# First stage of a hybrid layer rebuilt: modulation in column tiles, products between them, a filter made as sum and difference

## The chip, the cores and the metric

One core of one Trainium2 chip. The metric is the device time of one execution in microseconds (us). The engines are TensorE (PE; its weight loads PEld), VectorE (DVE), ScalarE (ACT), GpSimd (POOL) and SyncE (SP), which here only issues transfers.

## What is computed

One layer over 1024 latent and 256 context tokens of 1024 values, in fp32. Cut to what the change touches:

```python
mod = silu_c @ w_mod[l] + b_mod[l]              # w_mod is 1024 x 6144: shift, scale, gate, twice
mod_c = silu_cc @ w_mod[l] + b_mod[l]
hx = modulate(rms_norm(x, norm1_g[l]), sh1, sc1)
q = apply_axial_rope(rms_norm((hx @ w_q)..., q_norm_g[l]), cos, sin)     # k, v alike
# the filter of the long convolution
h = jnp.sin(fr * (z @ w1 + b1)); h = jnp.sin(fr * (h @ w2 + b2)); h = h @ w3
h = h * jnp.exp(-t * jnp.abs(deltas))
h_fwd, h_bwd = h[:, :HYENA_WIDTH], h[:, HYENA_WIDTH:]
kern = jnp.concatenate([h_fwd, zeros, h_bwd[1:][::-1]], axis=0)
kern = kern / jnp.sum(jnp.abs(kern), axis=0, keepdims=True)
# y = irfft(rfft(u) * rfft(kern)) + u * bias, then times x2
```

Then follow attention, the convolution, the output projection and a mixture of 16 experts, which the change leaves alone.

## The kernel before

The program is one sequence per engine, written out by hand; semaphores tie them together, and an engine does its list strictly in that order. The first stage makes three things.

**Modulation.** `mod_unit` (L215) multiplies one unit of `w_mod`, 1024 rows by 256 columns (1 MB), by SiLU of the two conditions. There are 24 units. For 16 of them (`rowu`) the weight operand is `silu_c`, 128x2, so that a unit is 8 products 2x256; ACT copies the two rows out (`rows_out`), and two small transposes (L816) turn them into columns. For the 8 units of the gates (`gatu`) the operand is `silu_b`, 128x128 of one repeated column, so that the gate lies in every partition, and one more product adds the bias (L228). SP loads the units through three buffers `wmod` (L557), each again when its unit is done.

**Filter.** Two layers of 64 with a sine (DVE makes the argument, ACT the sine), then the third layer (L835): 16 products 128x512 from 64 rows, eight for each half of `fw3`, each multiplied by the decay on DVE (L1506) into `hfwd` and `hbwd`. DVE then forms their sum and difference, adds up the absolute values to the norm `invn`, and `parts` (L1457 on, ten operations over 1024 columns) combines the tiles of each to `vsum` and `vdif`. PE turns these into spectra: `transform` (L211), 16 tiles, 58 products 128x512. DVE multiplies each by `invn`, adds the bias (L1564, L1568), and POOL stores it to `kscr`.

**Norm statistics of x.** POOL loads all ten token tiles into `xstat`, ACT squares and sums them (L1171), DVE makes `rstd`.

PE does in this order: units 0 to 3 around the filter's layers, the third layer, units 4 to 23, the transforms, then the QKV loop. That loop (`over_tiles`) goes over ten tiles of 128 tokens. For a tile, DVE scales the rows (`scale_rows`, L1554), PE transposes them (L853), ACT modulates them into `hfull` (L1223), DVE splits that into `hs_hi` and `hs_lo` (L1591, L1593), PE multiplies with `wqkv` (L285 to L287), SP copies `hs` to `hT` (`copy_h`, L593) and loads the next rows (`load_x`, L586), and `head_norm` on DVE and `turn` on POOL finish queries and keys. On each engine the first part of tile i+1 stands ahead of the second part of tile i.

## Time and profile before

| | us |
|---|---|
| median of three runs | 2528.32 (2523.13 to 2538.72) |
| the profiled execution | 2532.62 |
| its span in the trace | 2530.8 |
| PE busy | 2360.5 (93%) |
| DVE, ACT, POOL busy | 1814.3, 1455.5, 393.7 |
| first product of the QKV loop | 202.21 |

A row of the trace gives a start and a duration in us from the start of the span. An fp32 product of the program is two PE records there. Matmul ends are modelled, so the distance of starts is the rate. "idle before" is the engine's own idle time and what ended it. PEclk 1.00 is TensorE at 2.4 GHz, 0.50 at 1.2 GHz.

### The profile page before, as it was taken

To read this page: it belongs to the slowest core of one execution; us is meant where nothing else is said; L and a number is where in the kernel's file an instruction comes from. 1 tells how busy PE (TensorE), PEld (TensorE's weight loads), DVE (VectorE), ACT (ScalarE), POOL (GpSimd) and SP (SyncE) were. 2 spreads that over 40 slices of the span, in tenths; PEclk is the share of its full clock that TensorE was granted. 3 is DMA by queue.
4 is the path that set the end of the run, shared out by engine and by line. 5 is a ranking of instruction groups with operands and counts; after the bars stand their busy time and mean duration, and the time that the engine had idled before them with its cause. 6 is when DMAs were issued, how large, how long until landed. Compare 5 with 4: busy or idle time off the path is not lost.

```text
span 2530.8 us, 31156 instructions
## 1 busy us (share of the span) xinstructions
PE 2360.5 (93%) x10812; PEld 1832.2 (72%) x10812; DVE 1814.3 (72%) x1566; ACT 1455.5 (58%) x1552; POOL 393.7 (16%) x248
## 2 busy tenths in 40 slices
PE   7998899898999891899999999999999999999997
...
GB/s 227 292 182 127 119 58 9 172 25 11 1 0 1 100 117 190 305 364 368 384 367 368 381 367 370 382 368 370 376 367 374 382 369 369 378 367 370 381 372 181
DMA packets 326433, 652.38 MB, mean 258 GB/s; under 512 B 14789, under 2 KB 101193, under 8 KB 325676
## 3 DMA queue, kind: packets, MB, share of 16 engines
...
q10 hardware_dynamic: 488, 0.42, 0.1%
...
## 4 chain that ended last, share of the span: by engine, by line
issue 67%; PE 18%; POOL 8%; POOLq 4%; DMA 1%; DVE 1%; ACT 1%; DVEq 0%; ACTq 0%; SPq 0%
POOL prob L759 5%; PE psum L211 4%; PE psum L224 3%; PE psum L285 3%; PE psum L287 3%; PE psum L286 3%; POOLq L788 1%; POOL xg L773 1%; POOLq L790 1%; PE psum L835 1%; POOL out L791 1%; POOLq L735 1%; POOL rtmp L733 1%; POOLq L726 0%; DMA wmod<-in_w_mod 0%
## 5 line engine op out<-in xcount | busy, mean ns | idle before, releaser
L1850 DVE TENSOR_TENSOR lring<-wring,hring 128x2048 fp32r<-128x2048 f32 (+1 forms) x528 | 1164.5, 2253 | 172.8 <-ACT hring L1403 172.8
L1403 ACT ACTIVATE hring<-wring 128x2048 fp32r<-128x2048 f32 (+1 forms) x528 | 953.2, 1895 | 17.7 <-PE psum L287 13.5
L285 PE MATMUL psum<-hring,xe_hi 128*128 128x512 f32 (+1 forms) x1408 | 554.1, 394 | 19.8 <-DVE lring L1850 15.0
L287 PE MATMUL psum<-hring,xe_lo 128*128 128x512 f32 (+1 forms) x1408 | 544.6, 387 | 0.0
L286 PE MATMUL psum<-lring,xe_hi 128*128 128x512 f32 (+1 forms) x1408 | 543.4, 386 | 0.0
L285 PEld LDWEIGHTS psum<-hring,xe_hi 128*128 128x128 f32 x1408 | 266.0, 189 | 71.2 <-DVE lring L1850 18.0
L287 PEld LDWEIGHTS psum<-hring,xe_lo 128*128 128x128 f32 x1408 | 265.6, 189 | 51.9
L286 PEld LDWEIGHTS psum<-lring,xe_hi 128*128 128x128 f32 x1408 | 266.5, 189 | 48.6
L285 PE MATMUL psum<-hring,hidT_hi 128*128 128x512 f32 (+1 forms) x704 | 275.1, 391 | 1.4 <-DVE hidT_lo L1864 1.4
L286 PE MATMUL psum<-lring,hidT_hi 128*128 128x512 f32 (+1 forms) x704 | 274.6, 390 | 0.0
L287 PE MATMUL psum<-hring,hidT_lo 128*128 128x512 f32 (+1 forms) x704 | 274.4, 390 | 0.0
L1415 ACT ACTIVATE hidT_hi<-psum 128x512 fp32r<-128x512 f32 x96 | 54.0, 563 | 352.7 <-PE psum L1113 352.7
L787 POOL TENSOR_TENSOR idx_out<-idx,zero_i 128x1 uint32<-128x1 uint32 x16 | 32.6, 2036 | 1350.6 <-DVE yb L1873 1350.6
L759 POOL TENSOR_TENSOR prob<-prob,prcp 128x1280 f32<-128x1280 f32 x64 | 148.9, 2338 | 159.6 <-DVE prcp L1743 158.6
L285 PEld LDWEIGHTS psum<-hring,hidT_hi 128*128 128x128 f32 (+1 forms) x704 | 132.2, 188 | 31.5 <-DVE hidT_lo L1864 2.1
L287 PEld LDWEIGHTS psum<-hring,hidT_lo 128*128 128x128 f32 (+1 forms) x704 | 132.2, 188 | 27.7
L286 PEld LDWEIGHTS psum<-lring,hidT_hi 128*128 128x128 f32 (+1 forms) x704 | 132.2, 188 | 26.6
L1333 ACT ACTIVATE probT<-psum 128x512 f32<-128x512 f32 x128 | 70.8, 596 | 79.4 <-PE psum L998 79.3
L998 PE MATMUL psum<-ident,prob 128*128 128x128 f32 x640 | 95.6, 277 | 16.0 <-DVE probT L1734 7.7
L1739 DVE TENSOR_REDUCE nmax<-psum 128x1 f32<-128x1280 f32 x64 | 95.3, 1491 | 20.7 <-PE psum L976 20.6
L998 PEld LDWEIGHTS psum<-ident,prob 128*128 128x128 f32 x640 | 72.8, 141 | 38.0 <-ACT probT L1333 14.7
L975 PE MATMUL psum<-kT_hi,qT 128*128 128x512 f32 (+1 forms) x192 | 83.0, 432 | 5.7 <-ACT prob L1322 5.0
...
## 6 DMA issues: line engine op xcount, KB each, us to landing
wring<-in_w_gate SPq DMA_DIRECT2D x160, 1024.0 KB, 9.9
wring<-in_w_up SPq DMA_DIRECT2D x160, 1024.0 KB, 10.7
wring<-in_w_down SPq DMA_DIRECT2D x160, 1024.0 KB, 10.2
wmod<-in_w_mod SPq DMA_DIRECT2D x24, 1024.0 KB, 8.1
...
```

The source lines that it names most:

```text
L211: last = pe.matmul(psum[:, :], fm[:, j, c:c + P], src[:, w, j * HYW:(j + 1) * HYW], start=(n == 0), stop=(n == len(mm) - 1))
L224: last = pe.matmul(ps[0:P if gate else 2, 0:256], lhs, wmod[:, n % 3, k, :], start=(k == 0), stop=(k == DK - 1) and not gate)
L285: pe.matmul(ps, hi, w_hi, start=first, stop=False)
L286: pe.matmul(ps, hi, w_lo, start=False, stop=False)
L287: return pe.matmul(ps, lo, w_hi, start=False, stop=last)
L759: pool.tensor_tensor(prob[:, m, :], prob[:, m, :], prcp[:, m:m + 1].to_broadcast([P, KT * P]), ALU.mult).then_inc(S["pn_ok"], 1)
L975: pe.matmul(ps, q, kT_hi[:, hh, a * P:z * P], start=True, stop=False)
L998: last = pe.transpose(bank[6 + k % 2][:, (kt - a) * P:(kt - a + 1) * P], prob[:, b % 4, kt * P:(kt + 1) * P], ident[:, :])
L1333: last = act.activation(probT[:, b // 4 % 2, a:z, (b % 4) * P:(b % 4 + 1) * P], bank[6 + k % 2][:, 0:(z - a) * P].rearrange("p (a b) -> p ...
L1403: act.activation(hring[u % RH][0:r, 0:c], wring[u % RW][0:r, 0:c], ACT.Copy).then_inc(S["hi_ok"], counts(i, u))
L1739: v.tensor_reduce(nmax[:, s % 4:s % 4 + 1], psum[:, SET * (s % 2):SET * (s % 2) + KT * P], AX.X, ALU.max, negate=True).then_inc(S["mx_ok"], 1)
L1850: v.tensor_tensor(lring[u % RW][0:r, 0:c], wring[u % RW][0:r, 0:c], hring[u % RH][0:r, 0:c].bitcast(fp32), ALU.subtract).then_inc(S["lo_ok ...
```

## The change

- A unit is now 512 rows by 512 columns. `mod_unit` makes four products 32x512 of it, one for each 128 of its rows, each into its own 32 partitions of one bank; `silu_p` is the 128x32 operand, with two columns filled. Two units make a block (12 blocks). ACT copies a block out to `part`, and `mod_sums` adds the four groups: four products 128x2 for the eight blocks of shift and scale (L239), one product 128x512 for a gate block (L247), whose bias lies in a row of `part`.
- `keep_clock(n)`: n products 128x128 of `ident` whose result nobody reads, 37 of them in eight places.
- The third layer uses `fw3m`, sum and difference of the halves of `fw3`, made once on POOL, so that it yields `hsum` and `hdif` directly. The norm is the maximum of |sum| and |difference|, added up on PE in eight products 1x512 (L909); the division by it moves to the end of the convolution, and the bias into row 0 of `hsum`.
- Units 10 to 23 stand between the transforms, two behind each; the difference's transforms come first. ACT copies the spectra out instead of DVE.
- The statistics of x are taken tile by tile in the QKV loop (`tile_square`, `tile_root`, `variance`, `root`); `xstat` and its loads are gone.
- Tiles 0 and 1 are transposed between the transforms; `load_x` runs three tiles ahead of `copy_h`, and ahead of it in SP's list. The weights `wqkv` are loaded from transform 7 on, and split on ACT and DVE behind transforms 11 to 14 and behind tile 0.

```diff
...
+    wmod = at("wmod", [P, 3, 4, 512], 200)
...
+    LAYER3 = [(1, 0), (0, 0)] + [(1, tt) for tt in range(1, TT)] + [(0, tt) for tt in range(1, TT)]
+    FILT = [(1, k) for k in range(1, NCLS)] + [(0, 0), (1, 0)] + [(0, k) for k in range(1, NCLS)]
...
-    def mod_unit(pe, n, j):
+    def mod_unit(pe, n):
+        b, h = n // 2, n % 2
         pe.wait_ge(wm_in[n % 3], 16 * (n // 3 + 1))
-        gate = j in gatu
-        ps = bank[4 + n % 2]
-        if n >= 2:
-            pe.wait_ge(S["mrow_ok"], n - 1)
-        for k in range(DK):
-            lhs = silu_b[:, k, :] if gate else silu_c[:, k, :]
-            last = pe.matmul(ps[0:P if gate else 2, 0:256], lhs, wmod[:, n % 3, k, :],
-                             start=(k == 0), stop=(k == DK - 1) and not gate)
-        if gate:
-            g, o = gatu.index(j) // 4, (gatu.index(j) % 4) * 256
-            pe.matmul(ps[:, 0:256], ones[0:1, :], gate_b[0:1, g, o:o + 256],
-                      start=False, stop=True).then_inc(S["mod_ps"], 1)
+        if h == 0 and b >= 2:
+            pe.wait_ge(S["part_ok"], b - 1)
+        for j in range(4):
+            last = pe.matmul(bank[4 + b % 2][32 * j:32 * j + 32, :], silu_p[:, 4 * h + j, :], wmod[:, n % 3, j, :],
+                             start=(h == 0), stop=(h == 1))
+        last.then_inc(S["mod_ps"], 1)
+    def mod_sums(pe, b):
+        pe.wait_ge(S["part_ok"], b + 1)
+        if b < COLB:
+            for q in range(4):
+                last = pe.matmul(bank[7][:, 8 * b + 2 * q:8 * b + 2 * q + 2], part[0:98, b % 2, q * P:(q + 1) * P],
+                                 sel[0:98, 0:2], start=True, stop=True)
         else:
-            last.then_inc(S["mod_ps"], 1)
-        return gate
...
+            last = pe.matmul(bank[6][:, :], sel[:, 2 + m * P:2 + (m + 1) * P], part[:, b % 2, :], start=True, stop=True)
+        last.then_inc(S["sel_ps"], 1)
...
-            j = order[n]
+            j, h = order[n // 2], n % 2
             if n >= 3:
                 sp.wait_ge(S["mod_ps"], n - 2)
             sp.dma_start(wmod[:, n % 3, :, :],
-                         t["w_mod"][0, :, j * 256:(j + 1) * 256].rearrange("(k p) c -> p k c", p=P)
+                         t["w_mod"][0, h * 512:(h + 1) * 512, j * 512:(j + 1) * 512].rearrange("(k p) c -> p k c", p=P)
                          ).then_inc(wm_in[n % 3], 16)
-        for n in range(4):
+        sp.dma_start(sel[:, :], t["sel"]).then_inc(S["sel_in"], 16)
+        for n in range(3):
             load_wmod(n)
         sp.dma_start(decay[:, :, :], t["decay"].rearrange("(t p) c -> p t c", p=P)).then_inc(S["decay_in"], 16)
...
+        for n in range(3, 6):
+            load_wmod(n)
         sp.dma_start(fwd[:, :, :], t["fwd"]).then_inc(S["fwd_in"], 16)
-        for n in range(4, MU):
+        for n in range(6, MU):
...
+        def load_wqkv():
+            for k in range(0, DK, 2):
...
+        sp.wait_ge(S["kps"], NCLS - 1)
         def load_x(i, h, par):
             sp.wait_ge(S["xt_used"], i + 1)
             if is_ctx(i):
                 return
             sp.wait_ge(S["hs_ok"], i + 1)
+            if i == 0:
+                sp.wait_ge(S["kps"], 2 * NCLS)
+                for m in range(4):
+                    sp.wait_ge(kst[m], 16 * NCLS // 2)
+            else:
+                sp.wait_ge(S["hT_in"], 64 + 32 * i)
...
-        over_tiles(sp, load_x, copy_h)
+        load_x(0, 0, 0)
+        load_wqkv()
+        load_x(1, 0, 1)
...
+        load_x(2, 1, 0)
+        for i in range(KT):
+            if i + 3 < KT:
+                load_x(i + 3, (i + 3) // 2, (i + 3) % 2)
+            copy_h(i, i // 2, i % 2)
...
-        for i in range(KT):
...
+        pool.memset(part[:, :, :], 0.0)
+        pool.drain()
+        pool.sem_inc(S["part_z"], 1)
+        pool.wait_ge(S["filt_in"], 7 * 16)
+        pool.tensor_tensor(fw3m[:, 0, :], fw3[:, 0:HYW], fw3[:, HYW:2 * HYW], ALU.add)
+        pool.tensor_tensor(fw3m[:, 1, :], fw3[:, 0:HYW], fw3[:, HYW:2 * HYW], ALU.subtract).then_inc(S["w3_ok"], 1)
         for n in range(2 * NCLS):
...
+            pool.dma_start(kscr[FILT[n][0], FILT[n][1], :, :], kslot(n)).then_inc(kst[n % 4], 16)
...
+        pe.wait_ge(S["silup_ok"], 2)
...
+        def keep_clock(n):
+            for _ in range(n):
+                pe.matmul(bank[6][:, 0:P], ident[:, :], ident[:, :], start=True, stop=True)
+        mod_unit(pe, 0)
+        keep_clock(5)
+        mod_unit(pe, 1)
+        keep_clock(5)
+        mod_unit(pe, 2)
+        mod_sums(pe, 0)
+        keep_clock(4)
         pe.wait_ge(S["sin_ok"], 1)
         for h in (0, 1):
             last = pe.matmul(bank[2 + h][0:ORD, :], fw2[:, :], fsin[:, 0, h, :], start=True, stop=True)
         last.then_inc(S["l2_ps"], 1)
...
+        mod_unit(pe, 3)
+        keep_clock(5)
+        mod_unit(pe, 4)
+        mod_sums(pe, 1)
+        keep_clock(5)
+        mod_unit(pe, 5)
+        keep_clock(5)
         pe.wait_ge(S["sin_ok"], 2)
...
+        pe.wait_ge(S["w3_ok"], 1)
+        for i, (side, tt) in enumerate(LAYER3):
             if i >= 4:
                 pe.wait_ge(S["h_ok"], i - 3)
...
-        pe.wait_ge(S["habs_sum"], 1)
-        pe.wait_ge(S["ones_ok"], 1)
-        pe.matmul(bank[6][:, :], ones[:, :], habs[:, 0, 0:HYW], start=True, stop=True).then_inc(S["norm_ps"], 1)
-        for n in range(STAT0, MU):
-            if order[n] in gatu:
-                pe.wait_ge(S["silub_ok"], 1)
-                pe.wait_ge(S["brow_in"], 2 * 16)
-            unit(n)
+            pe.matmul(bank[i % 4][:, :], fsin[:, 1, tt // 4, (tt % 4) * P:(tt % 4 + 1) * P], fw3m[:, side, :],
+                      start=True, stop=True).then_inc(S["l3_ps"], 1)
+            if i in (6, 12):
+                mod_unit(pe, 6 + i // 12)
+                if i == 6:
+                    mod_sums(pe, 2)
+        for n in (8, 9):
+            mod_unit(pe, n)
+            keep_clock(4)
+            if n == 8:
...
-        for i in range(2 * NCLS):
-            side, tile = i // NCLS, i % NCLS
-            pe.wait_ge(S["v_ok"], 5 * side + STAGE[tile])
+        for i, (side, tile) in enumerate(FILT):
+            pe.wait_ge(S["v_ok"], (0 if side else 5) + STAGE[tile])
+            if (side, tile) == (1, 0):
+                pe.wait_ge(S["v_ok"], 6)
             if i >= 4:
                 pe.wait_ge(S["kmul"], i - 3)
             transform(pe, bank[i % 4], side, tile, (vsum, vdif)[side], vsum, fwd).then_inc(S["kps"], 1)
-            if i == 2 * NCLS - 3:
+            if i == 3:
...
+                pe.wait_ge(S["habs_ok"], 3)
+                for tt in range(TT):
+                    last = pe.matmul(bank[6][0:1, :], ones[:, 0:1], habs[:, 0, tt, :], start=(tt == 0), stop=(tt == TT - 1))
+                last.then_inc(S["norm_ps"], 1)
+            if i == 4:
+                pe.wait_ge(S["norm_ok"], 1)
+                for c in range(HC):
+                    last = pe.matmul(bank[7][:, 256 + c:257 + c], norm[0:1, c * P:(c + 1) * P], ones[0:1, 0:1],
+                                     start=True, stop=True)
+                last.then_inc(S["normc_ps"], 1)
+            for n in (2 * i + 10, 2 * i + 11):
+                if n < MU:
+                    mod_unit(pe, n)
+                if n % 2 == 0 and n <= MU:
+                    mod_sums(pe, n // 2 - 1)
+            if i == 11:
+                pe.wait_ge(S["gate_ok"], MB - COLB)
                 tile_transposes(0)
+            if i == 14:
+                tile_transposes(1)
...
+        def tile_square(i, h, par):
+            act.wait_ge(xt_in[par], h * 16 + 16)
+            act.activation(xsq[:, :], xt[:, par, :], ACT.Square, accum_out=stat[:, 0, par:par + 1]
+                           ).then_inc(S["ssq_ok"], 1)
+        def tile_root(i, par):
+            act.wait_ge(S["var_ok"], i + 1)
...
+        for i in range(2 * NCLS):
+            act.wait_ge(S["kps"], i + 1)
+            if i >= 4:
+                act.wait_ge(kst[i % 4], 16 * (i // 4))
+            act.activation(kslot(i), bank[i % 4][:, :], ACT.Copy).then_inc(S["kmul"], 1)
+            if 5 + i < MB:
+                rows_out(5 + i)
+            if COLB <= 4 + i < MB:
+                gate_out(4 + i)
+            if i == 9:
+                tile_square(0, 0, 0)
+            if i == 10:
+                tile_root(0, 0)
+            if i == 12:
+                modulate1(0, 0, 0)
+            if i == 13:
+                tile_root(1, 1)
+            if i == 11:
+                act.wait_ge(S["v_ok"], 10)
+                act.wait_ge(S["wqkv_in"], 16 * DK // 2)
+            if i >= 11:
+                for k in range(2 * (i - 11), min(2 * (i - 11) + 2, DK)):
+                    act.activation(wqkv_hi[:, k, :], wqkv[:, k, :], ACT.Copy).then_inc(S["wqkvhi_ok"], 1)
...
+        for i, (side, tt) in enumerate(LAYER3):
             v.wait_ge(S["l3_ps"], i + 1)
...
+            last.then_inc(S["h_ok"], 1)
+        v.drain()
+        parts(v, hdif, vdif, "v_ok")
+        v.wait_ge(S["habs_ok"], 2)
+        v.tensor_tensor(habs[:, 0, :, :], habs[:, 0, :, :], habs[:, 1, :, :], ALU.max).then_inc(S["habs_ok"], 1)
         v.wait_ge(S["norm_ps"], 1)
...
+            ahead = not (isinstance(i, int) and i == KT - 1)
+            if ahead:
+                variance(i + 1, 1 - par)
             v.wait_ge(S["full_ok"], i + 2)
-            if not (isinstance(i, int) and i == KT - 1):
+            if ahead:
+                root(i + 1, 1 - par)
```

PE's list around the filter's third layer, before (`fw_73` is `fw3`):

```order
L826 MATMUL psum<-fsin,fw_71 64x512 x2
L224 MATMUL psum<-wmod,silu_c 2x256 x8
L816 MATMUL psum<-ident,mod_row 128x2 x2
L224 MATMUL psum<-wmod,silu_c 2x256 x8
L816 MATMUL psum<-ident,mod_row 128x2 x2
L835 MATMUL psum<-fw_73,fsin 128x512 x16
L224 MATMUL psum<-wmod,silu_c 2x256 x8
```

And now, from the third layer on:

```order
L851 MATMUL psum<-ident 128x128 x5
L876 MATMUL psum<-fw3m,fsin 128x512 x7
L230 MATMUL psum<-wmod,silu_p 32x512 x4
L239 MATMUL psum<-sel,part 128x2 x4
L876 MATMUL psum<-fw3m,fsin 128x512 x6
L230 MATMUL psum<-wmod,silu_p 32x512 x4
L876 MATMUL psum<-fw3m,fsin 128x512 x3
L230 MATMUL psum<-wmod,silu_p 32x512 x4
L851 MATMUL psum<-ident 128x128 x4
L239 MATMUL psum<-sel,part 128x2 x4
```

Two units and a group of sums stand inside the 16 products, and two more units behind them.

PE's list where the transforms begin and end, before:

```order
L224 MATMUL psum<-wmod,silu_b 128x256 x8
L228 MATMUL psum<-gate_b,ones 128x256
L211 MATMUL psum<-vsum,fwd 128x512 x28
L211 MATMUL psum<-vdif,fwd 128x512 x2
L211 MATMUL psum<-vsum,fwd 128x512 x2
L211 MATMUL psum<-vdif,fwd 128x512 x18
L853 MATMUL psum<-ident,xn 128x128 x8
L211 MATMUL psum<-vdif,fwd 128x512 x8
L853 MATMUL psum<-ident,xn 128x128 x8
L285 MATMUL psum<-wqkv_hi,hs_hi 128x512
```

And now, at transforms 3 and 4 of 16:

```order
L219 MATMUL psum<-vdif,fwd 128x512 x4
L909 MATMUL psum<-habs,ones 1x512 x8
L230 MATMUL psum<-wmod,silu_p 32x512 x4
L239 MATMUL psum<-sel,part 128x2 x4
L230 MATMUL psum<-wmod,silu_p 32x512 x4
L219 MATMUL psum<-vdif,fwd 128x512 x4
L914 MATMUL psum<-ones,norm 128x1 x4
L230 MATMUL psum<-wmod,silu_p 32x512 x4
L247 MATMUL psum<-part,sel 128x512
L230 MATMUL psum<-wmod,silu_p 32x512 x4
```

The units that stood ahead of all transforms stand between them, with the sums, the norm (L909, L914) and the first gate block (L247).

ACT's list for one latent tile of the QKV loop, before and then now:

```order
L1223 ACTIVATE hfull<-psum,mod_t,scale_53 128x128 x8
L1239 ACTIVATE qsq<-psum 128x512
L1240 ACTIVATE qsq<-psum 128x128
L1241 ACTIVATE v_all<-psum 128x128
L1245 ACTIVATE qst<-qst 128x10
```

```order
L1262 ACTIVATE xsq,stat<-xt 128x1024
L1277 ACTIVATE hfull<-psum,mod_t,scale_52 128x128 x8
L1267 ACTIVATE stat<-stat 128x1
L1319 ACTIVATE qsq<-psum 128x512
L1320 ACTIVATE qsq<-psum 128x128
L1321 ACTIVATE v_all<-psum 128x128
L1325 ACTIVATE qst<-qst 128x10
```

The square of the next tile's rows stands ahead of the modulation, and the root for it behind.

## Rows read from the trace of the kernel before

**Rows 1.** Stages: us, busy per engine (x count), PEclk (granted clock), DMA share, GB/s
```profile
16.60:36.30 19.70, 19.17 (x75) 6.74 (x74) 12.02 (x14) 3.24 (x6) 0.00 (x0) 1.00 0.72 262
36.30:61.50 25.20, 25.20 (x34) 9.61 (x33) 10.37 (x15) 0.04 (x1) 0.00 (x0) 0.55 0.55 196
61.50:147.10 85.60, 82.84 (x365) 44.71 (x364) 46.97 (x43) 30.02 (x63) 4.22 (x8) 0.97 0.78 258
147.10:202.20 55.10, 52.02 (x133) 23.67 (x132) 27.46 (x37) 9.26 (x17) 9.09 (x16) 1.00 0.44 159
202.20:284.10 81.90, 71.66 (x392) 61.47 (x392) 42.79 (x76) 27.82 (x83) 50.12 (x49) 0.94 0.45 135
```

**Rows 2.** The same view, two stretches at lower clock
```profile
38.90:66.10 27.20, 27.20 (x38) 9.73 (x37) 13.31 (x17) 3.05 (x1) 0.00 (x0) 0.50 0.42 141
202.70:206.00 3.30, 3.30 (x10) 2.55 (x9) 0.00 (x0) 2.45 (x8) 0.09 (x1) 0.50 0.71 206
```

**Rows 3.** Timeline of PE: start us, us, line, tiles, shapes, xcount [idle before]
```profile
78.81 3.62 PE L224 MATMUL psum<-wmod,silu_c 128*2 128x256 f32 x16
...
121.47 3.72 PE L224 MATMUL psum<-wmod,silu_b 128*128 128x256 f32 x16
...
147.13 24.30 PE L211 MATMUL psum<-vsum,fwd 128*128 128x512 f32 x56
...
190.15 1.04 PE L853 MATMUL psum<-ident,xn 128*128 128x128 f32 x8
...
202.21 0.50 PE L285 MATMUL psum<-wqkv_hi,hs_hi 128*128 128x512 f32 x1 [1.10 <-DVE hs_lo L1593]
```

**Rows 4.** Costliest groups by form, router products: busy us, mean ns
```profile
L1060 PE MATMUL psum<-w_r,hs 128*128 128x16 f32 x128 | 18.1, 286 | 0.4 <-ACT logit L1372 0.4
```

**Rows 5.** Column tiles of attention: timeline, then two narrow stretches by tile
```profile
636.44 8.80 PE L982 MATMUL psum<-probT,v_all 128*64 128x512 f32 x40 [0.33 <-ACT prob L1322]
...
L982 PE MATMUL psum<-probT,v_all x2: 643/644/644, 636.4 to 636.4; 128*64 128x512 f32 x2
...
L982 PE MATMUL psum<-probT,v_all x4: 593/618/644, 636.4 to 636.9; 128*64 128x512 f32 x4
```

**Rows 6.** Timeline of DVE: first and eighth operation of one `parts`
```profile
91.35 1.23 DVE L1460 TENSOR_TENSOR vsum<-hfwd 128x1024 f32<-128x1024 f32 x1 [0.51 <-issue]
...
99.65 1.22 DVE L1469 SCALAR_TENSOR_TENSOR vsum<-vsum,hfwd 128x1024 f32<-128x1024 f32 x1
```

**Rows 7.** DMA issues: KB, median us to landing; from 4:60, then 66:91
```profile
wmod<-in_w_mod SPq DMA_DIRECT2D x7, 1024.0 KB, 13.2
fwd<-in_fwd SPq DMA_DIRECT2D x1, 2944.0 KB, 17.0
...
wmod<-in_w_mod SPq DMA_DIRECT2D x6, 1024.0 KB, 5.3
```

**Rows 8.** Timeline, one QKV tile; the last row is ACT at 91.66
```profile
248.27 0.51 PE L285 MATMUL psum<-wqkv_hi,hs_hi 128*128 128x512 f32 x1 [0.98 <-DVE hs_lo L1593]
...
250.25 0.78 SPq L586 DMA_DIRECT2D xt<-in_x  x1
...
260.25 0.50 PE L285 MATMUL psum<-wqkv_hi,hs_hi 128*128 128x512 f32 x1 [1.99 <-DVE hs_lo L1593]
...
249.35 2.88 ACT L1223 ACTIVATE hfull<-psum,mod_t,scale 128x128 f32<-128x128 f32 x8
...
255.74 1.38 DVE L1554 TENSOR_SCALAR xn<-xt,rstd 128x1024 f32<-128x1024 f32 x1 [4.03 <-DMA xt<-in_x]
...
258.46 1.73 DVE L1593 TENSOR_TENSOR hs_lo<-hfull,hs_hi 128x1024 fp32r<-128x1024 f32 x1
...
251.78 1.71 POOL L724 TENSOR_TENSOR qn<-qn,head_g 128x512 f32<-128x512 f32 x2 [2.84 <-DVE qn L1623]
...
259.35 1.58 POOL L736 TENSOR_TENSOR qk_all<-rtmp 128x320 f32 x1 [0.23 <-issue]
...
91.66 0.60 ACT L1171 ACTIVATE psum<-xstat 128x512 f32<-128x512 f32 x1
```

298 lines of the change are left out of this document (139 added, 159 removed).

## The prediction

> **What bounds the kernel now.** I read first the view by stage, which gives each engine's busy time and the granted clock in stretches of the start [rows 1]. PE is busy through all of it: 25.2 of 25.2 us in the filter's third layer, 82.8 of 85.6 in the units that follow, 52.0 of 55.1 in the transforms. DVE has 47.0 and 27.5 us of work there, and the transfers take 0.78 and 0.44 of the time. So up to the first QKV product at 202.2 us [rows 3] the kernel is PE's list, worked off in order, and what leaves this list, or leaves the low clock, leaves the span. Later stages wait only for the end of this one; none of their instructions changes but one form of multiplication, four times on DVE. In the QKV loop it is otherwise: PE has 71.7 us of work in 81.9 [rows 1], and each tile starts with a wait for `hs_lo` [rows 8].
>
> Two kinds of row show what PE's work costs. A unit of the modulation takes 3.62 us in the two-column form, and 3.72 in the gate form [rows 3], though the result has two useful rows. And the third layer runs at 0.50 of the clock: from 38.9 to 66.1 us PE is never idle, and still stands at 1.2 GHz [rows 2].
>
> **The change, by stretches of PE's list.**
>
> *A unit.* The price of a 512-column product is 24.30 us for 56 records, 0.434 each, 0.87 for the two of a product [rows 3]. Four such products one after the other would be 3.5 us. Does a 32-column tile run beside the others? The trace has no such tile, but attention multiplies into two 64-column tiles by turns. Its 40 records take 8.80 us, 0.22 each, half of 0.434; and they start in pairs: in the first 0.16 us two have started, both at 636.4, and the next two at 636.9 [rows 5]. Two records of the same tile can't load different weights at once, so a pair is one from each tile, and tiles do run side by side. Carried over to four tiles: 8 records in the time of 2, 0.87 us a unit. Bounds: 0.87 from this, 1.73 if never more than two run at once (which is all that the rows show), 3.5 if none. I take 0.87, since nothing in the pairs hints at a limit of two.
> The Trainium skill ("TensorE: Matmul & The Clock Gate", Measured speedup vs the span model) has 2.38 for three column tiles; an estimate from that ratio is 1.1 us a unit, and 3 us more in the sum. No run here shows it yet.
>
> *To the start of the third layer*, before 36.3. The first three loads stand ahead of decay and are no later than before. Loads 3, 4 and 5 now stand behind decay (2.1 MB). At 258 GB/s over a share of 0.78 a busy queue moves 331 GB/s [rows 1], 3.2 us per MB; some 9.4 MB up to load 5 end at about 33. The sines on DVE and ACT are as before; between them PE has six units, 29 fillers and two groups of sums in place of four units and their transposes, about as much time at the low clock of the start. I take 35.5, 2 either way.
>
> *The third layer.* Its 16 products cost 0.87 each at full clock and 1.73 at half. Load 6 stands behind `fwd` (3 MB), 13.5 MB after the start, so it lands near 46, and unit 6 stands behind seven products. Full clock: products to 41.6, wait to 46, unit and sums 2.0, six products, unit 7, three products, 56.7. Half from the third product on: 44.9, wait to 46, end at 66.8. The row decides for half [rows 2]; but two units and a group of sums of 128 and 98 rows now stand among the 64-row products, and behind 61.5, where units take over again, the same trace is back at full clock at 66.1. I take 62, the middle.
> By the Trainium skill (the same page, HAM clock gate: activity releases the throttle) unbroken work should hold 2.4 GHz, and the end would be 56.7. The trace disagrees: 27.2 us without a gap at 0.50 [rows 2].
>
> *To transform 1.* DVE needs its last multiplication and eight operations of `parts`, 91.35 to 100.87 in the row, 9.5 us [rows 6]. Units 8 and 9, the fillers and sums, transform 0 and units 10, 11 are about 9 us of PE work and lie under it. Start of transform 1: 62 + 0.8 + 9.5 = 72.3.
>
> *Transforms 1 to 15* and what stands between. 56 products by 0.87 are 48.6. The norm's 8 are 6.9. Twelve units by 0.87 are 10.4. Three groups of sums have 8 records each with a small moving side; the router's are such, 18.1 us for 128 [rows 4], 0.14 each, 1.1 a group, 3.4. The norm's four tiny ones 1.1. Four gate sums 3.5. Two tile transposes 2.1 [rows 3]. Together 76.0. The transfers: per transform two units and one store, 2.36 MB, 7.1 us at 331 GB/s, against 6.3 us of PE; that is 0.8 for five steps, less what was landed ahead and the pause of the norm: 2. One load alone lands in 5.3 us [rows 7] and is needed 7 after its issue, so the three buffers don't add to it. End: 72.3 + 76 + 2 = 150.3.
> Not on the path: DVE's half of the norm and the second `parts`, which has from transform 4 to 7 (over 15 us) for its first three operations; ACT's copies, under 2 us per 6; the stores on POOL's queue, four slots deep. With that cover gone each would cost its own length.
>
> *To the first QKV product.* DVE still has six splits of `wqkv` behind tile 0, which can't begin before transform 13's statistics: I take 2.5 us behind PE's end (0 to 5). QKV starts at 152.8, 49.4 earlier than 202.2.
>
> *The QKV loop.* A tile takes 11.98 us, 248.27 to 260.25 [rows 8]. Its cycle is SP's: `load_x` issued at 250.25, behind the copies of `hs`; rows there at 255.74, where DVE had waited 4.03 us; `hs_lo` done at 260.19 [rows 8]. Now the load stands ahead of the copy by three tiles, and that wait goes. Late next is ACT and DVE: after `hs_lo`, ACT takes the root of `head_norm` (the modulation starts 1.1 after the product of 248.27), a square of 1024 (twice the 0.60 of 512), the modulation (2.9) and a root; DVE then five small ones, `xn`, and the split, which took 4.45 from 255.74 to 260.19. For the five small ones I take 1.3, a third of the 3.5 us in which `head_norm`, with as many small ones and three long, stands between 248.27 and POOL's start at 251.78. Together 1.1 + 1.3 + 2.9 + 0.3 + 1.3 + 4.4 = 11.3. POOL's `turn`, 251.78 to 260.93 [rows 8] and one more 1.3 us of DVE for it, allows no less than 10.5. So 0.5 a tile, over eight tiles 4 us. Bounds: 11 gained, 4 lost.
>
> *Sum.* 49.4 + 4 = 53.4 off the span of 2530.8, and so off the execution of 2532.6. That one stands 4.3 above the median of 2528.3; off the median: 2475.
>
> **The rivals.**
> 1. *Never more than two tiles at once.* For it: only pairs are seen. Twelve units on the path and some before it add 0.87 each, 12 us, of which the 2 us of DMA wait are given back: 2485.
> 2. *No tile beside another* (the change doesn't do what it says): 2.6 us more for 12 units, 10 for those before, 2 back, 39 us: 2514. Against it the pairs [rows 5].
> 3. *A rule that speaks against tiles:* every change between whole array and tiles stops PE. Twelve units have 24 such changes. In the row the idle time at entry is 0.33 [rows 5] and has another cause; at that price it is 8 us: 2483. [...]
> 4. *The QKV loop gets longer.* The statistics stand in each tile's chain. At 13 us a tile it loses 10 instead of gaining 4: 2489.
> 5. *Slower: the clock stays at half through the transforms.* Place: 72 to 150 us. After 2 us of idle PE the trace shows 3.4 us at half [rows 2, 3]; waits for loads between every pair of units could keep it there. Then 76 us of work are 152, and the time 2475 + 76 + 5 = 2556. It decides from 53 us of work at half on. Against it: with 2.8 us of waits in 61.5 to 147.1 the clock was 0.97 [rows 1].
>
> **How the numbers follow.** Chances: the forecast, with its clock either way in the third layer, 0.62; rival 1, 0.15; rival 2, 0.05; rival 3, 0.07; rival 4, 0.06; rival 5, 0.05. The predicted time is the first. Its own bounds: 5 either way from the third layer's clock, 2.5 from the splits, 7 down and 8 up from the loop; taken together 2464 to 2486. With rivals 1, 3 and 4 the range is 2462 to 2495, which leaves out rivals 2 and 5 and the outer ends of the others, 2 in 10. A measurement of this kernel can tell about 1%, 25 us, from no change. Faster by more: all but 2 and 5, 0.90; within: rival 2, 0.05; slower: 0.05.
>
> **What the profile would show.** Unit records in fours, 0.87 us a unit; pairs mean rival 1. Third layer ending near 62, with a clock between 0.5 and 1. First product of transform 1 near 72, QKV near 153. DVE no longer waiting for `xt`, tiles 11.5 apart. The clock between 72 and 150 near 1. It would be wrong if PE waits at v_ok or for loads by more than 5 us, or if a later stage, shifted as a whole, changes its length.

## The result and the profile after

The changed kernel takes 2492.1 us in the median of four runs (2485.7 to 2503.2), the kernel before 2532.2 in the same comparison: 40.1 apart. The ratio of the comparison is 0.986 (0.982 to 0.989), which on 2528.3 is 36 us of gain (28 to 45) where 53 were forecast. In the profiled executions the spans are 2530.8 and 2496.3, 34.5 apart.

The same view by stage as [rows 1], for the changed kernel: the third layer; the part of it at the lower clock; from transform 1 to the last transform; the QKV loop. The columns are those of [rows 1].

```profile
33.78:62.60 28.82, 27.88 (x58) 10.22 (x57) 11.41 (x18) 4.10 (x2) 0.00 (x0) 0.63 0.60 222
41.40:65.10 23.70, 23.70 (x53) 8.44 (x46) 7.83 (x11) 5.77 (x3) 0.00 (x0) 0.50 0.41 145
73.47:154.60 81.13, 78.41 (x284) 30.61 (x280) 30.10 (x45) 26.68 (x48) 7.86 (x14) 1.00 0.73 259
157.48:262.54 105.06, 89.00 (x472) 76.59 (x473) 71.25 (x147) 44.22 (x130) 60.45 (x60) 0.89 0.39 115
```

PE's timeline, which answers to [rows 3]: a unit of the modulation (L230) in the third layer and one between transforms, the third layer (L876), transform 1 (L219), and the first QKV product (L301).

```profile
33.78 6.48 PE L876 MATMUL psum<-fw3m,fsin 64*128 64x512 f32 x14
41.20 1.86 PE L230 MATMUL psum<-wmod,silu_p 128*32 128x512 f32 x8 [0.94 <-DMA wmod<-in_w_mod]
...
44.79 10.60 PE L876 MATMUL psum<-fw3m,fsin 64*128 64x512 f32 x12
...
72.48 1.07 PE L230 MATMUL psum<-wmod,silu_p 128*32 128x512 f32 x8
73.47 3.70 PE L219 MATMUL psum<-vdif,fwd 128*128 128x512 f32 x8
...
157.48 0.80 PE L301 MATMUL psum<-wqkv_hi,hs_hi 128*128 128x512 f32 x1 [2.89 <-DVE wqkv_lo L1708]
```

The forecast by its own landmarks:

| | forecast | measured |
|---|---|---|
| third layer starts, ends (us) | 35.5, 62 | 33.8, 62.6 |
| a unit, start to start | 0.87 | 0.99 |
| transform 1 starts | 72.3 | 73.5 |
| transforms 1 to 15: PE's work, waits | 76.0, 2 | 78.4, 2.7 |
| first QKV product | 152.8 | 157.5 |
| from there to the first product with `wh` | 104.1 (before 108.1) | 112.6 |
| rest of the span (before 2220.5) | as before | 2226.2 |

So the first stage gave 44.7 of the 49.4 us expected. The QKV loop took 4.5 instead of giving 4. The rest is 5.7 longer. Over the 13 profiles of the changed kernel and its variants below it lies between 2218.5 and 2229.9, 2225.7 in the mean; over three of the kernel before and its variant between 2220.5 and 2223.4, 2222.4 in the mean. So most of the 5.7 can be scatter; whether some 3 us of it belong to the change, and what moves it, stays open.

### The profile page after: what moved, and what is told of

The parts are those of the page before. It is cut to its first block, busy times and chain, and to the rows that moved or that the text cites. A ratio compares the mean times of both kernels' runs of the same rounds, so it can differ in the third digit from the quotient of the medians.

```text
span 2496.3 us, 31014 instructions
## 1 busy us (share of the span) xinstructions
PE 2327.8 (93%) x10740; PEld 1811.3 (73%) x10740; DVE 1800.8 (72%) x1594; ACT 1462.0 (59%) x1549; POOL 389.8 (16%) x241
## 4 chain that ended last, share of the span: by engine, by line
issue 68%; PE 16%; POOL 8%; POOLq 4%; DMA 2%; DVE 1%; ACT 1%; ACTq 0%; DVEq 0%; SPq 0%
POOL prob L796 5%; PE psum L219 4%; PE psum L301 3%; PE psum L302 3%; PE psum L303 3%; POOLq L825 1%; POOL xg L810 1%; POOLq L827 1%; DMA wmod<-in_w_mod 1%; POOL out L828 1%; PE psum L230 1%; POOLq L772 1%; POOL rtmp L770 1%; PE psum L876 1%; POOLq L763 0%
## 5 line engine op out<-in xcount | busy, mean ns | idle before, releaser
L1483 ACT ACTIVATE hring<-wring 128x2048 fp32r<-128x2048 f32 (+1 forms) x528 | 953.2, 1895 | 18.0 <-PE psum L303 13.5
L301 PE MATMUL psum<-hring,xe_hi 128*128 128x512 f32 (+1 forms) x1408 | 554.7, 394 | 19.9 <-DVE lring L1942 15.2
L301 PEld LDWEIGHTS psum<-hring,xe_hi 128*128 128x128 f32 x1408 | 266.6, 189 | 71.8 <-DVE lring L1942 18.1
L301 PE MATMUL psum<-hring,hidT_hi 128*128 128x512 f32 (+1 forms) x704 | 275.0, 391 | 1.4 <-DVE hidT_lo L1956 1.4
L301 PEld LDWEIGHTS psum<-hring,hidT_hi 128*128 128x128 f32 (+1 forms) x704 | 132.1, 188 | 31.6 <-DVE hidT_lo L1956 2.0
```

Of the source, the lines that this page charges most:

```text
L301: pe.matmul(ps, hi, w_hi, start=first, stop=False)
L1483: act.activation(hring[u % RH][0:r, 0:c], wring[u % RW][0:r, 0:c], ACT.Copy).then_inc(S["hi_ok"], counts(i, u))
```

## The experiments: column tiles

**The whole array again.** The unit without tiles:

```
-            last = pe.matmul(bank[4 + b % 2][32 * j:32 * j + 32, :], silu_p[:, 4 * h + j, :], wmod[:, n % 3, j, :],
-                             start=(h == 0), stop=(h == 1))
+            last = pe.matmul(bank[4 + b % 2][:, :], silu_p[:, 4 * h:4 * h + 4, :], wmod[:, n % 3, j, :],
+                             start=(h == 0 and j == 0), stop=(h == 1 and j == 3))
```

> The changed kernel with one edit: each of the four products of a modulation unit takes all 128 columns of PE (the four 32-column operands side by side as one operand), so that no column tiles are used. The modulation's sums come out different; all instructions after them are the same. Theory (four column tiles run side by side, and this is where the first stage's gain comes from): the 8 records of a unit take 3.5 to 3.7 us in place of 1.06; the 14 units behind the third layer add 2.6 each (36 us), the two inside it, at half clock, up to 5 each, those before it up to 8 more: the first QKV product moves from 157.5 to between 195 and 215, back to where the kernel before had it (202.2). Rival (the transfers pace the units, the tiles gain little): PE gets idle time back, and the first QKV product comes before 185.

**Two tiles of 64 columns** for the same products:

```
+            c = 64 * (j % 2)
-            last = pe.matmul(bank[4 + b % 2][32 * j:32 * j + 32, :], silu_p[:, 4 * h + j, :], wmod[:, n % 3, j, :],
-                             start=(h == 0), stop=(h == 1))
+            last = pe.matmul(bank[4 + b % 2][c:c + 64, :], silu_p[:, 4 * h + 2 * (j % 2):4 * h + 2 * (j % 2) + 2, :],
+                             wmod[:, n % 3, j, :], start=(h == 0 and j < 2), stop=(h == 1 and j >= 2))
```

> The changed kernel with one edit: the four products of a modulation unit go into two tiles of 64 columns instead of four of 32 (operands side by side in pairs; the modulation's sums come out different). Theory (a unit costs as many product times as it has products one behind the other): 8 records take 1.75 to 1.95 us, 0.87 more than the four-column form's 1.06; the first QKV product comes 10 to 18 us later than 157.5. Rival (a tile costs by itself, for its weights and for the change of mode, not by what runs beside it): the unit stays near 1.0 to 1.2 us and QKV within 3 us of 157.5.

**The two units of a block together**, behind the sums of the block before:

```
-            for n in (2 * i + 10, 2 * i + 11):
-                if n < MU:
-                    mod_unit(pe, n)
-                if n % 2 == 0 and n <= MU:
-                    mod_sums(pe, n // 2 - 1)
+            if 2 * i + 10 <= MU:
+                mod_sums(pe, i + 4)
+            for n in (2 * i + 10, 2 * i + 11):
+                if n < MU:
+                    mod_unit(pe, n)
```

> The changed kernel with one edit: behind each transform the sums of the block before come first and the two units of a block stand together, where sums stood between them. Nothing is left out. Theory (a change between the whole array and column tiles costs about 0.1 us, which is why a unit takes 0.98 from start to start and not 0.87, and a transform between units 3.63 and not 3.47): a pair of units takes 1.85, two changes fewer per transform, and the first QKV product comes 1.5 us earlier than 157.5. Rival (the 0.11 is a unit's own, for its four first weights, whatever stands beside it): a pair takes 1.96, nothing moves by more than 0.5 us.

PE's timeline at the clock of 2.4 GHz: units on the whole array, then in two tiles, then sums, a pair of units and a transform of the grouped form.

```profile
34.75 3.60 PE L230 MATMUL psum<-wmod,silu_p 128*128 128x512 f32 x8
```

```profile
63.71 1.94 PE L231 MATMUL psum<-wmod,silu_p 128*64 128x512 f32 x8
```

```profile
66.13 0.95 PE L239 MATMUL psum<-sel,part 98*128 98x2 f32 x8
67.01 1.92 PE L230 MATMUL psum<-wmod,silu_p 128*32 128x512 f32 x16
68.87 3.70 PE L219 MATMUL psum<-vdif,fwd 128*128 128x512 f32 x8
```

The same eight records take 3.60, 1.94 and 1.06 us in one, two and four tiles: four tiles do run side by side. Without them the first QKV product comes at 198.2 and the kernel takes 2537.0 us, 1.0046 of the kernel before (1.0023 to 1.0069). So the whole gain of the first stage hangs on the tiles: in the kernel before, with its third layer at the same clock, the first QKV product comes at 188.3 (b_same, below), so that the new order without tiles is 9.9 us slower than the old one. With two tiles the first QKV product comes at 163.0, only 5.5 us later than 157.5 where 10 to 18 were expected, and the one time is 2506.3. The reason lies in the clock, which the next section is about: in these three runs the third layer stood at 2.4 GHz, in the changed kernel for the most part at 1.2. The run to compare with is a_group, at 2.4 too and with the first QKV product at 145.6: two tiles cost 17.4 us against it, and no tiles 52.6.

The pair in the last fence goes from 67.01 to 68.87, 1.86 us, and two units alone take 1.98. The sums take 0.88 from start to start and 0.98 in the changed kernel, the transform ahead of them 3.54 and 3.63. That is 0.31 us for two changes fewer between tiles and the whole array, 0.1 to 0.2 a change. From the first product of transform 0 to QKV it is 87.6 us in place of the changed kernel's 88.8: 1.2 of the 1.5 expected. The one time is 2487.5.

## The experiments: the clock of the third layer

**The changed kernel once more.**

> The changed kernel once more, unchanged. Theory 1 (its granted clock in the third layer is not fixed by the program: it depends on how small waits ahead of it fall out in one execution): times fall into two groups, near 2486 and near 2500, and this profile shows either 1.2 GHz in the third layer as before (it ends at 61 to 63 us, QKV at 157) or 2.4 GHz (it ends at 51 to 53, QKV at 146 to 148). Theory 2 (the 64-row products lower the clock each time): this profile shows 0.50 from about 41 us again, the layer ends at 61 to 63, and all times lie within 5 us of each other.

**No wait for unit 6.**

```
-            if i in (6, 12):
+            if i in (8, 13):
                 mod_unit(pe, 6 + i // 12)
-                if i == 6:
+                if i == 8:
                     mod_sums(pe, 2)
```

> The changed kernel with one edit: units 6 and 7 stand behind the 9th and the 14th product of the third layer, not behind the 7th and 13th, so that unit 6 is not waited for (PE idled 0.94 us for its load at 40.3, and the clock fell at 41.3). Theory 1 (that wait is what lets the clock fall): 2.4 GHz through the third layer, which ends at 51 to 53; QKV at 146 to 148; 2483 to 2488 in every run. Theory 2 (the 64-row products lower it): 0.50 from about 41 us, the layer ends at 61 to 63, 2495 to 2503.

**A longer wait for unit 6**, the same lines with 4 in place of 6:

> The changed kernel with one edit: unit 6 stands behind the 5th product of the third layer, so that PE waits longer for its load (products end about 38, the load lands at 41). Theory 1 (a wait here lets the clock fall): 0.50 from 39 to 42 us on, the layer ends at 62 to 65, QKV at 157 to 160, 2495 to 2505. Theory 2 (the wait has no part in it): the same share of high and low clock as the unchanged kernel shows, and at high clock an end at 53 to 55.

The view by stage, the third layer alone (to the start of the unit or fillers behind it): first the changed kernel again, then without the wait, then with the longer one.

```profile
33.35:61.89 28.54, 27.54 (x66) 9.28 (x65) 13.08 (x20) 5.13 (x3) 0.00 (x0) 0.68 0.60 222
```

```profile
33.25:50.74 17.49, 17.49 (x57) 6.94 (x56) 11.36 (x18) 1.77 (x2) 0.00 (x0) 1.00 0.82 303
```

```profile
33.44:65.14 31.70, 28.74 (x58) 10.87 (x57) 11.60 (x18) 4.10 (x2) 0.00 (x0) 0.63 0.55 201
```

The first and the last have a wait ahead of unit 6, here in their timelines of PE; the middle one has none:

```profile
40.83 1.07 PE L230 MATMUL psum<-wmod,silu_p 128*32 128x512 f32 x8 [1.00 <-DMA wmod<-in_w_mod]
```

```profile
33.25 8.19 PE L876 MATMUL psum<-fw3m,fsin 64*128 64x512 f32 x18
41.37 1.07 PE L230 MATMUL psum<-wmod,silu_p 128*32 128x512 f32 x8
```

```profile
33.44 4.55 PE L876 MATMUL psum<-fw3m,fsin 64*128 64x512 f32 x10
40.95 1.23 PE L230 MATMUL psum<-wmod,silu_p 128*32 128x512 f32 x8 [2.96 <-DMA wmod<-in_w_mod]
```

Taking away one microsecond of idle PE takes 11 us off the layer: the first QKV product comes at 145.4 in place of 155.5, and the kernel takes 2486.6 us (2484.2 to 2487.2) beside 2494.2 (2493.3 to 2500.0) for the changed kernel in the same comparison; with the longer wait it takes 2502.7 (2500.5 and 2504.9). Over all profiles with fillers and 64-row products the level goes with this wait: with 0.94 to 2.96 us of it (the changed kernel twice, and four others) the clock is at 1.2 GHz for the most part of the layer, without it (a_late, a_group, a_pairs, a_whole, a_all) at 2.4 throughout. The two groups of times that theory 1 of the first run expected didn't come in this comparison: all four times stand at a mean granted clock, over the whole execution, of 0.960 to 0.964. But the first comparison has them. There the changed kernel took 2498.1 and 2503.2 us at a mean clock of 0.961 and 0.960, and 2485.7 and 2486.1 at 0.966 and 0.969, which are the time and the clock of the kernel without the wait (2484.2 to 2487.2 at 0.967 and 0.968). So in two of its eight executions the changed kernel probably kept its clock; no profile shows these two, and whether the wait was missing in them isn't known. The gain of 36 us is a mean over both levels.

**Without the fillers.** `keep_clock` issues nothing:

```
-            for _ in range(n):
+            for _ in range(0):
                 pe.matmul(bank[6][:, 0:P], ident[:, :], ident[:, :], start=True, stop=True)
```

> The changed kernel with one edit: the 37 filler products, whose results nobody reads, are left out. Theory (they hold the clock up to the third layer): the granted clock falls before 33.8 us, the first seven products of the third layer run at 1.2 GHz, it ends at 66 to 69 instead of 62.6, and the first QKV product comes 3 to 6 us later than 157.5. Rival (the clock falls inside the third layer whether they stand there or not, and loads and sines pace what is before it): the third layer starts within 1 us of 33.8 and everything behind it within 1.5 us.

The stretch at the lower clock, in the view by stage:

```profile
18.20:76.00 57.80, 54.24 (x125) 18.83 (x127) 27.00 (x34) 11.62 (x8) 0.00 (x0) 0.50 0.68 247
```

The clock fell at 18 us and stayed down until 76; the layer ended at 66.4 and QKV began at 163.0. The fillers do what they stand for, in this profile. It is the one of 2494.4 us, with a mean clock of 0.956. The other execution without fillers took 2483.7 us at 0.970, so the clock must have stood high in most of the start there. Both levels occur without fillers too, and two executions don't tell how often; the ratio, 0.986 (0.981 to 0.991), is the changed kernel's own.

**128-row products.** Both operands of the layer get zeros in rows 64 to 127:

```
-    fsin = at("fsin", [ORD, 2, 2, 512], 106)
-    fw3m = at("fw3m", [ORD, 2, HYW], 114)
+    fsin = at("fsin", [P, 2, 2, 512], 106)
+    fw3m = at("fw3m", [P, 2, HYW], 114)
...
+        pool.memset(fsin[ORD:P, 1, :, :], 0.0)
+        pool.drain()
+        pool.memset(fw3m[ORD:P, :, :], 0.0)
+        pool.drain()
```

> The changed kernel with one edit: both operands of the third layer have 128 rows, the second 64 filled with zeros by POOL at the start (the same sums come out), so that each product takes all rows of PE. The wait ahead of unit 6 stays. Theory 1 (the 0.9 to 1.0 us wait decides, whatever the products are): 0.50 from 41 to 44 us on as in the six runs with that wait, the third layer ends at 59 to 63, QKV at 155 to 158, 2491 to 2500. Theory 2 (a wait among 64-row products does it, and 128-row products carry the clock over the wait): 1.00 through the layer, which ends at 51 to 53, QKV at 146 to 148, 2484 to 2488.

PE's timeline at unit 6, and the stretch of the layer in the view by stage:

```profile
40.97 1.06 PE L230 MATMUL psum<-wmod,silu_p 128*32 128x512 f32 x8 [1.13 <-DMA wmod<-in_w_mod]
```

```profile
33.45:51.40 17.95, 16.82 (x57) 6.85 (x56) 10.91 (x18) 2.07 (x2) 0.00 (x0) 1.00 0.82 301
```

A wait of 1.13 us, and the clock stays at 2.4 GHz; QKV at 146.7, 2483.7 and 2487.9 us, both at a mean clock of 0.968. This points to theory 2: the 64-row products alone did not lower the clock, nor did the wait alone in this profile, and the two together did in six profiles of six. It isn't shown, since two of eight executions of the changed kernel seem to have kept the clock with 64 rows. A product costs the same with 64 rows and with 128 (6.48 and 6.38 us for 14 records), so the zeros are free.

**The kernel before once more.**

> The kernel before once more, unchanged. Its third layer stood at 0.50 in one profile (36.3 to 61.5 us) and at 1.00 in the profile of the same instructions with the QKV loads alone moved (34.8 to 48.3). Theory 1 (one or the other falls out by chance in the start, and the profiled execution of 2532.6 was one with the lower clock): if the layer is at 1.00 here, it takes 13.5 to 14, the first QKV product comes at 190 to 193 and the time is 2519 to 2525; if it is at 0.50, 202 and 2527 to 2540. Theory 2 (the moved loads, 140 us later, have a part in it): 0.50 and 202 again. The QKV loop takes 107 to 109 in either case.

Its third layer and the first product behind it:

```profile
33.69:47.70 14.01, 14.01 (x35) 5.99 (x34) 10.38 (x15) 0.00 (x0) 0.00 (x0) 1.00 1.00 356
```

This is the stretch that [rows 1] shows at 0.55 and 25.2 us. Here it takes 14.0, the first QKV product comes at 188.3 and the time is 2522.4. So the execution from which the forecast was made lost 11.2 us to the lower clock in this one place, and the kernel before shows both levels with the same instructions and no wait beyond 0.53 us ahead of the layer in either. What decides between them is left open. It does little to the gain of the first stage: at the lower clock in both kernels the first QKV product moves from 202.2 to 157.5, 44.7 us, and at the higher in both from 188.3 to 145.4 (a_late), 42.9.

## The experiments: the start and the tiles of QKV

**Splits and tile 1's root earlier.**

```
         pe.wait_ge(S["wqkvlo_ok"], DK)
+        pe.wait_ge(S["kmul"], 2 * NCLS)
...
-            if i == 13:
-                tile_root(1, 1)
-            if i == 11:
+                tile_root(1, 1)
+            if i == 10:
                 act.wait_ge(S["v_ok"], 10)
                 act.wait_ge(S["wqkv_in"], 16 * DK // 2)
-            if i >= 11:
-                for k in range(2 * (i - 11), min(2 * (i - 11) + 2, DK)):
+            if i in (10, 11):
+                for k in range(4 * (i - 10), 4 * (i - 10) + 4):
...
-                low_wqkv(0, 2)
+                low_wqkv(0, DK)
             normalise(i, h, par)
-            if first:
-                low_wqkv(2, DK)
```

> The changed kernel with one edit ahead of the QKV loop: ACT rounds all eight parts of wqkv behind transforms 10 and 11 rather than in pairs behind 11 to 14, DVE splits all eight ahead of tile 0's hs_lo, and ACT takes tile 1's root directly behind tile 0's modulation. Theory (the first product waits 2.9 us for the last split and 1.7 us for xn of tile 1, which waits for ACT): both waits go, the QKV products start 3.5 to 5 us earlier, 88.8 us from the first product of a transform to the first QKV product become 84 to 85.5, the loop is as before (112). Rival (PE waits for something else in their place, the hs_lo of tile 0 or the last store): less than 1.5 us.

From the first product of transform 0 to QKV it is 84.7 us in place of 88.8: both waits went, 4.1 us. The time of its one run is 2491.0.

**The kernel before with the earlier loads alone:**

```
+            if i:
+                sp.wait_ge(S["hT_in"], 64 + 32 * i)
...
-        over_tiles(sp, load_x, copy_h)
+        load_x(0, 0, 0)
+        load_x(1, 0, 1)
+        load_x(2, 1, 0)
+        for i in range(KT):
+            if i + 3 < KT:
+                load_x(i + 3, (i + 3) // 2, (i + 3) % 2)
+            copy_h(i, i // 2, i % 2)
```

> The kernel before with one part of the change alone: the loads of the QKV tiles stand up to three tiles ahead of the copies of hs on SP's queue, with the statistics up front as that kernel has them. Theory (in the change two edits of the QKV loop work against each other: the earlier loads take away DVE's 4 us wait per tile, the statistics in the tile's chain put as much back): with the first alone a tile takes 10.4 to 11.0 us in place of 11.9, bound by POOL's and DVE's work; from the first QKV product to the first with wh 98 to 101 us in place of 108.1; 2512 to 2520. Rival (POOL's 9.2 us and PE's products bound the tile at about 12 whatever the loads do): 106 to 109, and no change in the time.

Its timeline from one tile to the next, on DVE and POOL, which answers to [rows 8]:

```profile
228.47 2.60 POOL L732 TENSOR_TENSOR qn<-qn,head_g 128x512 f32<-128x512 f32 x2 [1.00 <-DVE qn L1631]
...
237.84 0.69 DVE L1629 TENSOR_TENSOR qn<-psum,qst 128x512 f32<-128x512 f32 x1 [1.11 <-POOL qk_all L744]
...
238.65 0.74 DVE L1562 TENSOR_SCALAR xn<-xt,rstd 128x1024 f32<-128x1024 f32 x1
...
238.81 2.60 POOL L732 TENSOR_TENSOR qn<-qn,head_g 128x512 f32<-128x512 f32 x2 [1.00 <-DVE qn L1631]
```

The 4.03 us wait of [rows 8] is gone, a tile takes 10.34 us (228.47 to 238.81), and each engine of the pair now waits for the other about 1 us: POOL's turn is the bound. The loop takes 98.5 us in place of 108.1, and the kernel before gets faster by 0.4% (ratio 0.996, 0.994 to 0.998), by this part alone: 2516.8 us in the median of eight runs.

**The changed kernel with the loads back behind the copies:**

```
-        load_x(2, 1, 0)
         for i in range(KT):
-            if i + 3 < KT:
-                load_x(i + 3, (i + 3) // 2, (i + 3) % 2)
             copy_h(i, i // 2, i % 2)
+            if i + 2 < KT:
+                load_x(i + 2, (i + 2) // 2, (i + 2) % 2)
```

> The changed kernel with one edit: on SP's queue the load of a QKV tile stands behind the copies of hs again, as in the kernel before, two tiles ahead of its use. Theory (since the statistics are taken in the loop, the square waits for the load, and the whole chain behind it): the load lands 5 to 6 us behind hs_lo, a tile takes 15 to 17 us in place of 12.1, the loop 25 to 40 us more than 112, 2515 to 2530: the earlier loads are what the statistics in the loop need. Rival (the load lands in the shadow of the products): 112 to 115, 2490 to 2500.

Tiles of 15.7 to 16.2 us, a loop of 141.4, and 2528.0 us. So in the changed kernel the earlier loads are worth 29 us, while the statistics in the loop cost 14, if the whole difference between the two kernels' loops (98.5 against 112.6) is put down to them.

**Square and root one tile earlier.** In ACT's list and in DVE's:

```
-            ahead = not (isinstance(i, int) and i == KT - 1)
-            if ahead:
-                tile_square(i + 1, h + par, 1 - par)
...
-            if ahead and not (isinstance(i, int) and i == 0):
-                tile_root(i + 1, 1 - par)
+            if two and not (isinstance(i, int) and i == 0):
+                tile_square(i + 2, h + 1, par)
+                tile_root(i + 2, par)
...
             if ahead:
-                root(i + 1, 1 - par)
                 scale_rows(i + 1, h + par, 1 - par)
+            if two:
+                variance(i + 2, par)
...
                             ).then_inc(S["hs_ok"], 1)
+            if two:
+                root(i + 2, par)
```

> The changed kernel with one edit in the QKV loop: square and root of a tile's statistics are taken one tile earlier (ACT's square and root of tile i+2 directly behind the modulation of tile i, DVE's five small operations behind hs_lo of tile i), out of the chain from one hs_lo to the next. The same numbers are computed. Theory (the chain qst root, square, modulation, root, five small ones, xn, hs_hi, hs_lo is the tile's 12.1 us): 1.2 of square, 0.3 of root and 2.2 of small operations leave it, POOL's 9.2 to 10.5 us or DVE's own 10.4 us of work become the bound, a tile takes 10.4 to 11.0 and the loop up to the first product with wh is 9 to 13 us shorter than 112. Rival (DVE's work, not the chain, paces the tile): 12 us a tile, within 3 us of 112.

From the fourth tile on a tile takes 11.2 to 11.4 us, where most took 12.0 to 12.3 and two 13.4 and 13.5; 10.4 to 11.0 were expected. The loop takes 104.1, 8.5 less than 112.6. But the first QKV product comes 7.4 us later (162.9 against 155.5): DVE waited 6.3 us for tile 2's square, which stands behind the last transform on ACT, ahead of tile 0's `hs` and the splits of `wqkv`:

```profile
154.42 0.15 DVE L1628 TENSOR_SCALAR stat<-stat 128x1 f32<-128x1 f32 x1 [6.29 <-ACT xsq L1262]
```

So the time, 2497.6 us, is no better.

**All together**, with the units moved, the sums ahead of a pair, the splits earlier, and square and root earlier, with tile 2's square ahead of ACT's last copy and its root behind. The root's small operations become four:

```
-            newton(v, c(3), c(1), c(4))
+            v.scalar_tensor_tensor(c(4), c(3), c(3), c(1), ALU.mult, ALU.mult)
+            v.drain()
+            v.tensor_scalar(c(4), c(4), -0.5, 1.5, ALU.mult, ALU.add)
+            v.drain()
+            v.tensor_tensor(c(3), c(3), c(4), ALU.mult)
...
+            if i == 15:
+                tile_square(2, 1, 0)
```

> The changed kernel with what the other runs point to, together: units 6 and 7 two and one products later in the third layer, sums ahead of each pair of units, the splits of wqkv as in the edit above, and in the QKV loop square and root one tile earlier, begun so that tile 2's don't hold up the first product, with one small DVE operation fewer in the root (the same product of three factors in one operation). The same numbers are computed. Theory (the gains stand in different places of the chain and add): the third layer ends at 50 to 52, the first QKV product comes at 137 to 141, a QKV tile takes 10.8 to 11.4 us and the loop 101 to 105; 2468 to 2478, 8 to 18 below the 2486.6 of the kernel with only the units moved. Rival (what is gained ahead is given back in the loop, since DVE is full and its tile does not get shorter than 11.9): loop 110 to 112, 2480 to 2484.

2469.2 us (2468.3 to 2478.4), a ratio to the kernel before of 0.979 (0.977 to 0.982): faster than either kernel. The third layer ends at 51.3, the first QKV product comes at 141.1, a tile takes 11.4, the loop 102.7. The times bear out that the gains add; the tile is at the upper end of what was expected.

## Why the forecast came out 17 us too low

**The unit and what stands around it.** The mechanism was right: the pairs of [rows 5] carried over to four tiles, and rivals 1 and 2 (two at once, none at once) fell by a_pairs and a_whole. Of rival 3, the changes of mode, the mechanism is real and the price was too high: 0.1 to 0.2 us each, not 0.33. The term "0.87 us a unit" left it out: 12 units by 0.12 are 1.4, and six transforms of four products take 3.63 us where 3.47 were reckoned, one of two 1.82 for 1.74, 1.1 together. These 2.5 us are what PE's work in transforms 1 to 15 has over 76.0 (2.4); the errors of the other terms cancel.

By the Trainium skill ("TensorE: Matmul & The Clock Gate", Measured speedup vs the span model) a unit would have been the estimated 1.1 us. The rows give 0.99, about midway between this and my 0.87; a unit on the whole array takes 3.43 to 3.54 from start to start, 3.5 times as much.

**The third layer.** The end at 62 came true at 62.6, by luck and not by its working. Load 6 "lands near 46" in the forecast; unit 6 began at 41.2, when the load had landed. The reckoning had 331 GB/s, and the queue moved more:

```profile
18.00:35.00 17.00, 15.36 (x107) 9.24 (x104) 6.79 (x9) 3.91 (x5) 0.00 (x0) 1.00 1.06 407
35.00:40.00 5.00, 5.00 (x12) 1.79 (x10) 4.66 (x9) 0.00 (x0) 0.00 (x0) 1.00 0.96 373
```

Two figures of the working don't come out of its own terms either: at half clock from the third product on the first seven end at 45.9, not 44.9, and the layer at 67.3, not 66.8. The middle stays at 62. And the clock "in the middle" was a choice between two readings, of which either can be had: 50.7 without the wait, 62.6 with it. The forecast read from [rows 2] that 64-row products stand at half clock; they run at 2.4 GHz in b_same and in a_late. It didn't ask what a short wait among them would do, though it forecast such a wait.

**The start of QKV.** 2.9 us of wait for the splits (2.5 forecast) and 1.74 for `xn` of tile 1, for which the forecast had no term. a_split took both away.

**The QKV loop: the step that failed.** The sum 1.1 + 1.3 + 2.9 + 0.3 + 1.3 + 4.4 = 11.3 has the right chain, from one `hs_lo` to the next: in the tile from 231.54 to 243.54 the same six terms are 1.08 + 1.04 + 2.74 + 0.33 + 2.18 + 4.63 = 12.00. (From 11.98 the sum leaves 0.7 a tile; the forecast then took 0.5 without a reason.) One term of it is mis-sized: "for the five small ones I take 1.3". DVE's timeline in the changed kernel, the five of them from the reciprocal to `xn`: first and last ahead of the loop, first and last of one tile, and all of the tile that takes 13.5 us.

```profile
148.07 0.16 DVE L1631 RECIPROCAL stat<-stat 128x1 f32<-128x1 f32 x1 [4.76 <-ACT stat L1267]
...
149.25 0.75 DVE L1638 TENSOR_SCALAR xn<-xt,stat 128x1024 f32<-128x1024 f32 x1
...
223.97 0.17 DVE L1631 RECIPROCAL stat<-stat 128x1 f32<-128x1 f32 x1 [2.00 <-ACT stat L1267]
224.21 0.71 DVE L1528 TENSOR_TENSOR stat<-stat 128x1 f32<-128x1 f32 x1
225.00 0.76 DVE L1530 TENSOR_TENSOR stat<-stat 128x1 f32<-128x1 f32 x1
225.84 0.15 DVE L1532 TENSOR_SCALAR stat<-stat 128x1 f32<-128x1 f32 x1
226.07 0.80 DVE L1534 TENSOR_TENSOR stat<-stat 128x1 f32<-128x1 f32 x1
227.15 1.26 DVE L1638 TENSOR_SCALAR xn<-xt,stat 128x1024 f32<-128x1024 f32 x1 [0.28 <-issue]
...
236.73 0.16 DVE L1631 RECIPROCAL stat<-stat 128x1 f32<-128x1 f32 x1 [1.70 <-ACT stat L1267]
...
238.91 1.47 DVE L1638 TENSOR_SCALAR xn<-xt,stat 128x1024 f32<-128x1024 f32 x1 [0.17 <-issue]
```

And POOL's timeline beside the middle ones:

```profile
224.03 0.88 POOL L770 TENSOR_TENSOR rtmp<-qn,rope 128x320 f32<-128x320 f32 x1 [0.32 <-issue]
224.87 0.88 POOL L771 TENSOR_TENSOR rtmp<-qn,rope 128x320 f32<-128x320 f32 x1
225.98 0.87 POOL L773 TENSOR_TENSOR qk_all<-rtmp 128x320 f32 x1 [0.23 <-issue]
```

Ahead of the loop, with POOL at rest, the five take 1.2 us, close to what the forecast reckoned. In the two tiles shown they take 3.2 and 2.2, and over the eight tiles of the loop 1.2, 3.3, 2.2, 2.3, 2.2, 3.2, 2.2 and 3.1: 9.3 us more than eight times 1.3, where the whole loop missed its forecast by 8.5. The difference goes with POOL: an operation that takes 0.16 alone ends where POOL's ends (224.92 and 224.91, 225.76 and 225.75, 226.87 and 226.85). Of the 24 small TENSOR_TENSORs of the loop's statistics 17 take 0.52 to 0.87, and each of the 17 ends 0.01 to 0.03 us behind an operation of POOL; the other seven take 0.16. `turn` fills most of POOL's tile, and the small operations stand just where it runs. No run took POOL's work away; that the term stands in the chain is borne out by a_sq, which moved it out, with square and root, and got 8.5 us of the loop back.

The Trainium skill ("SBUF — State Buffer", SBUF: two separate sides) has DVE operations with two SBUF inputs and GpSimd's share a port pair as an exclusive lock. The trace agrees for the TENSOR_TENSOR above. This was a rule against the change that the forecast could have weighed.

Two smaller errors stand in the same term. `xn` to the next product took 4.6 us (238.91 to 243.54), not 4.4. And the tile of 11.98 us in [rows 8] was the baseline, while the eight tiles of that loop average 11.73 (202.21 to 296.05); those of the changed kernel average 12.29 (157.48 to 255.82). So 0.5 off a tile became 0.56 on it, and rival 4, the longer loop, came true in half: it had 13 us a tile and gave it 6 in 100. The bound "4 lost" is where the term ended.

**Rival 5**, a low clock through the transforms, fell: 1.00 from 73.5 to 154.6.

**Together:** 4.7 us in the first stage, 8.5 in the loop and 5.7 in the rest of the span, whose cause stays open, make the 18.9 us between 53.4 and 34.5.
